# Own buffers for three x blocks, an earlier page table, and another order for the samples' projections

## The edit

Blocks 2, 3 and 31 get buffers that nothing else holds (31's is free after the last chunk of conditioning), and block 32 takes the second buffer. Blocks 2 and 3 are issued with 0 and 1. The page table and the partitions' numbers come among the first small loads, and the index is computed in the setup. Behind stage 7 the samples' rows stand ahead of the last squares on PE, with the layer norm's rows second; the transposition of the samples' keys and the bound follow the squares, and the spatial gate of the samples comes after the bound's input. The constants of the samples are loaded as soon as the samples' columns are there, and the gathers wait for the u product and not for the whole chain.

```diff
+        x4 += [A1[:, c:c + 2048].bitcast(F32).rearrange("p (a c) -> p a c", a=4) for c in (32768, 34816, 47328)]
...
-        xbuf = [i % 4 for i in range(31)] + [0, 1]
+        xbuf = [0, 1, 4, 5] + [i % 4 for i in range(4, 31)] + [6, 1]
...
-        idx = xn[3][:, 320:448].bitcast(I32)
-        ptb = xn[3][:, 768:896].bitcast(I32)
+        idx, ptb = [A1[:, c:c + 128].bitcast(I32) for c in (51584, 51712)]
...
 # TensorE, after the eight stages
-            for j in range(4):
-                squares(('K', 7, j), 7 * 16 + j * 4)
-            for hh in range(2):
-                squares(('Q', 7, hh), 128 + 56 + hh * 4)
...
             rows('ks', hT, 512, 0, 32)
-            bank = fill('ksT').bitcast(BF16)
...
+            rows('lns', hT, 2048, 0, 32)
             rows('vs', hT, 1024, 0, 32)
             for s in range(4):
                 rows(('vs', s), hT, 1024, s * 8, (s + 1) * 8)
...
-            rows('lns', hT, 2048, 0, 32)
+
+            for j in range(4):
+                squares(('K', 7, j), 7 * 16 + j * 4)
+            for hh in range(2):
+                squares(('Q', 7, hh), 128 + 56 + hh * 4)
+            bank = fill('ksT').bitcast(BF16)
...
+            bank = fill('bound')
+            pe.wait_ge(*v_g8.at('most'))
+            pe.transpose(bank[0:2, 0:128], mxq[:, 0:2], idf[:]).then_inc(*banks.done('bound'))
             bank = fill('sgs')
...
 # ScalarE
+                if key == 'ks':
+                    ln_squares('lns', 32)
+                    ln_root('lns', 32, 0)
...
 # VectorE
+            dve.tensor_scalar(idx, ptb, 32.0, sm2[:, 0:1], ALU.mult, ALU.add).then_inc(*v_s.inc('idx'))
...
+            ln_sums('lns', 32, 0)
+            squares(('K', 7, 0))
+            squares(('K', 7, 1))
             for s in range(4):
+                if s == 2:
+                    dve.wait_ge(*d_stg[2].at(29))
+                    ln_rows('lns', 32, 0, vln)
...
 # GpSimd
             pool.wait_ge(*v_s.at('idx'))
-            pool.wait_ge(*banks.ready('lns'))
+            pool.wait_ge(*banks.ready('us'))
...
 # SyncE
-                if i in (2, 3):
+                if i in (6, 7):
                     sp.wait_ge(*banks.gone(('ada', 2)))
-                if i >= 4:
-                    sp.wait_ge(*v_st.at(('xn', i - 4 if i < 31 else i - 3)))
+                elif i == 31:
+                    sp.wait_ge(*banks.gone(('ada', 11)))
+                elif i >= 4:
+                    sp.wait_ge(*v_st.at(('xn', i - 4 if i < 31 else 29)))
...
-            x_load(0)
-            x_load(1)
+            for i in range(4):
+                x_load(i)
...
-            for i in range(2, 8):
+            for i in range(4, 8):
                 x_load(i)
...
-                    x_load(g * 4 + 8 + j if g < 6 else g * 4 + 7 + j)
+                    if g < 6 or (g, j) == (6, 0):
+                        x_load(g * 4 + 8 + j)
...
-                if g < 5:
+                if g < 6:
                     x_load(g * 4 + 11)
...
+            sp.wait_ge(*v_hT.at('sample'))
+            for out, in_ in ((b31r, sb31_in.to_broadcast([128, 64])), (SBT.rearrange("p r c -> p (r c)"), sbias_in),
+                             (SBN[0:8, :], snew_in), (dsl[0:64, :], dsel_in)):
+                sp.dma_start(out=out, in_=in_).then_inc(*d_sc.inc())
...
-            sp.wait_ge(*banks.gone('negC'))
-            for out, in_ in ((ptb, pt_in), (sm2[:, 0:1], pidx_in), (b31r, sb31_in.to_broadcast([128, 64])),
-                             (SBT.rearrange("p r c -> p (r c)"), sbias_in), (SBN[0:8, :], snew_in), (dsl[0:64, :], dsel_in), (blkm, blk_in)):
-                sp.dma_start(out=out, in_=in_).then_inc(*d_sc.inc())
+            sp.wait_ge(*p_nsq.at(('Q', 7, 1)))
+            sp.dma_start(out=blkm, in_=blk_in).then_inc(*d_sc.inc())
```

More of the change, by code:

```diff
@@ L431, in build_program @@
         d_bac = [dsig("b_ada%d_in" % i) for i in range(2)]
-        d_xt = [dsig("x_%d_in" % i) for i in range(4)]
+        d_xt = [dsig("x_%d_in" % i) for i in range(7)]
         d_wach = [dsig("w_ada%d_in" % i) for i in range(4)]
@@ L636, in tensor @@
                 mm.then_inc(*banks.done(key))
-            rows('lns', hT, 2048, 0, 32)
+            for j in range(4):
[3 more added lines that the diff above has]
+            bank = fill('ksT').bitcast(BF16)
+            pe.wait_ge(*banks.gone('ks'))
+            for h in range(4):
+                mm = pe.transpose(bank[:, h * 32:(h + 1) * 32], k16[0:32, h * 128:(h + 1) * 128], idb[0:32, 0:32])
+            mm.then_inc(*banks.done('ksT'))
+            bank = fill('bound')
+            pe.wait_ge(*v_g8.at('most'))
+            pe.transpose(bank[0:2, 0:128], mxq[:, 0:2], idf[:]).then_inc(*banks.done('bound'))
             bank = fill('sgs')
@@ L642, in tensor @@
             mm.then_inc(*banks.done('sgs'))
-            bank = fill('bound')
-            pe.wait_ge(*v_g8.at('most'))
-            pe.transpose(bank[0:2, 0:128], mxq[:, 0:2], idf[:]).then_inc(*banks.done('bound'))
             bank = fill('negC')
@@ L1024, in scalar @@
                 e.then_inc(*(banks.out(key) if i else a_row.inc('ks')))
-            ln_squares('lns', 32)
-            ln_root('lns', 32, 0)
+                if key == 'ks':
+                    ln_squares('lns', 32)
+                    ln_root('lns', 32, 0)
             def probs(j):
@@ L1333, in vector @@
                     ada(5 + 2 * g)
[L1334 to L1337, removed]
             dve.memset(VS[:, :, :, 128:129], 1.0).then_inc(*v_g8.inc('ones'))
@@ L1342, in vector @@
             dve.tensor_copy(k16[0:32, :], banks.ap('ks')[0:32, :]).then_inc(*banks.out('ks'))
-            dve.wait_ge(*banks.ready('ksT'))
-            dve.tensor_copy(SK[:], banks.ap('ksT').bitcast(BF16)[:, 0:128].rearrange("p (h t) -> p h t", h=4)).then_inc(*banks.out('ksT'))
+            ln_sums('lns', 32, 0)
+            squares(('K', 7, 0))
+            squares(('K', 7, 1))
             for s in range(4):
+                if s == 2:
+                    dve.wait_ge(*d_stg[2].at(29))
+                    ln_rows('lns', 32, 0, vln)
                 dve.wait_ge(*banks.ready(('vs', s)))
@@ L1350, in vector @@
                 dve.tensor_copy(dst, banks.ap(key)[:, 0:128].rearrange("p (h t) -> p h t", h=4)).then_inc(*banks.out(key))
-            dve.wait_ge(*d_stg[2].at(29))
-            ln_sums('lns', 32, 0)
-            ln_rows('lns', 32, 0, vln)
+            for j in range(2, 4):
+                squares(('K', 7, j))
+            for hh in range(2):
+                squares(('Q', 7, hh))
             dve.wait_ge(*d_gsg.end())
@@ L1360, in vector @@
             dve.tensor_copy(vlb[0:32, :], vln).then_inc(*v_g8.inc('vlb'))
-            dve.wait_ge(*banks.ready('sgs'))
-            dve.wait_ge(*v_hT.at('sample'))
-            dve.tensor_tensor(gtmp[:, 0:128], banks.ap('sgs')[:, 0:128], bsSB[:], ALU.add).then_inc(*banks.out('sgs'))
-            dve.wait_ge(*banks.gone('sgs'))
-            dve.tensor_tensor(SGS[:], gtmp[:, 0:128].rearrange("p (g t) -> p g t", g=4), us, ALU.mult)
             dve.wait_ge(*p_nsq.at(('Q', 7, 1)))
@@ L1370, in vector @@
             dve.tensor_reduce(mxq[:, 1:2], bNorm[:, 128:192], AX.X, ALU.max).then_inc(*v_g8.inc('most'))
+            dve.wait_ge(*banks.ready('ksT'))
+            dve.tensor_copy(SK[:], banks.ap('ksT').bitcast(BF16)[:, 0:128].rearrange("p (h t) -> p h t", h=4)).then_inc(*banks.out('ksT'))
             dve.wait_ge(*banks.ready('bound'))
@@ L1377, in vector @@
             dve.tensor_copy(negC, banks.ap('negC')[:, 0:1]).then_inc(*banks.out('negC'))
+            dve.wait_ge(*banks.ready('sgs'))
+            dve.wait_ge(*v_hT.at('sample'))
+            dve.tensor_tensor(gtmp[:, 0:128], banks.ap('sgs')[:, 0:128], bsSB[:], ALU.add).then_inc(*banks.out('sgs'))
+            dve.wait_ge(*banks.gone('sgs'))
+            dve.tensor_tensor(SGS[:], gtmp[:, 0:128].rearrange("p (g t) -> p g t", g=4), us, ALU.mult)
             dve.wait_ge(*d_sc.end())
-            dve.tensor_scalar(idx, ptb, 32.0, sm2[:, 0:1], ALU.mult, ALU.add).then_inc(*v_s.inc('idx'))
             bb = b31r.rearrange("p (a c) -> p a c", a=1)
@@ L1969, in sync @@
                 sp.dma_start(out=out, in_=in_).then_inc(*d_boot.inc())
-            x_load(0)
-            x_load(1)
+            for i in range(4):
+                x_load(i)
             for out, in_ in ((su0, biasg), (su1, maskg), (sml[:, 12:16], b31_in.to_broadcast([128, 4])), (lamt, lam4.to_broadcast([128, 256])),
-                             (sml[:, 8:9], gsub_in), (su3[:, 0:512], wsT_in), (su3[:, 512:640], tril_in), (su3[0:32, 640:768], wsS_in),
+                             (sml[:, 8:9], gsub_in), (ptb, pt_in), (sm2[:, 0:1], pidx_in), (su3[:, 0:512], wsT_in), (su3[:, 512:640], tril_in), (su3[0:32, 640:768], wsS_in),
                              (su3[0:32, 768:800], trilS_in), (bsSB[:], bsS_in.to_broadcast([128, 128])), (brB[:], br_in.to_broadcast([128, 20])),
```

## The program it belongs to

```python
h = rmsnorm(x) * (1 + sc1) + sh1           # sc1, sh1 from silu(c) @ w_ada + b_ada
z = h @ p['w_in']
q, k, v, u, vs = split(z)                  # new k and v rows are outputs too
past_k = cache_k[page_table, l]            # samples: 64 pages of 128 keys per sequence
past_v = cache_v[page_table, l]
o = attend(q, k, v, lam)                   # two softmax maps per head, minus lam times the second
vs = layernorm(vs.reshape(B, T, N_SG_GROUPS, SG_CH), p['g_sg_ln'], p['b_sg_ln'])
sg = u * spatial_gate(vs, p['w_s'], p['b_s'])
m = concatenate([o, sg]) @ p['w_o']
x = x + g1 * m
h = rmsnorm(x) * (1 + sc2) + sh2
x = x + g2 * hier_moe(h, p)                # top 1 of 4 groups, top 2 of 4 experts in it
```

## Baseline

| | |
|---|---|
| median of 3 runs | 1868.9 us (1865.39 to 1876.83) |
| profiled execution, its own time | 1874.45 us |
| span of its slowest core (core 5) | 1872.9 us |
| spans of the 8 cores | 1805.5 to 1872.9 us |
| PE busy | 1246.1 us (67%) |
| DVE busy | 773.3 us (41%) |
| ACT busy | 724.9 us (39%) |
| PE idle for the turn of x blocks, first 500 us | 77.7 us, longest 32.3 us |

### Its profile

How to read it: one execution, slowest core, us unless ns; L and a number is a source line. 1 busy time by engine, 2 the same in 40 slices (tenths; PEclk the granted TensorE clock), 3 DMA queues, 4 the chain that set the end, 5 groups by cost and what they waited for, 6 DMA issues and landing times.

```text
span 1872.9 us, 30385 instructions; the slowest of 8 cores (1805.5 to 1872.9 us)
## 1 busy us (share of the span) xinstructions
PE 1246.1 (67%) x10480; PEld 731.3 (39%) x10480; DVE 773.3 (41%) x1728; ACT 724.9 (39%) x1026; POOL 330.1 (18%) x374
## 2 busy tenths in 40 slices
PE   2178978848478787777875876875167879878200
PEld 0144545534355465465454532333133334434000
DVE  0155645525323332334253566664422223222477
ACT  1243433322376576576655642342011222212233
POOL 1000000000222222322231210000112223221331
PEclk8588989879688888898978887897588989988655
DMA  9956977964599999999999974499386677776683
GB/s 172 194 119 114 169 139 112 158 93 97 92 148 153 146 153 141 152 146 151 148 167 150 146 131 116 125 174 178 120 294 199 236 236 231 230 257 232 244 260 133
DMA packets 88440, 311.59 MB, mean 166 GB/s; under 512 B 15539, under 2 KB 36224, under 8 KB 83809
## 3 DMA queue, kind: packets, MB, share of 16 engines
q0 software_dynamic: 51744, 223.65, 66.3%
q1 hardware_dynamic: 36550, 86.00, 13.8%
HBM read 490.56 MB, written 101.10 MB: 316 GB/s over the span
## 4 chain that ended last, share of the span: by engine, by line
PE 37%; DMA 31%; DVE 13%; issue 9%; ACT 8%; POOL 1%; DVEq 1%; SPq 0%; ACTq 0%; another core or an unknown queue 0%; POOLq 0%
DMA s_A<-wbscr,s_A 8%; DMA s_A<-cache_v,s_xn 4%; PE pb L531 4%; PE pb L679 4%; DMA s_A<-xp 4%; PE pb L878 3%; DMA vp<-s_W 3%; PE pb L698 3%; PE pb L538 3%; PE pb L905 3%; PE pb L885 3%; PE pb L662 3%; DMA s_W<-cache_k,s_xn 2%; DMA s_W<-h2scr,s_A 2%; PE pb L735 2%
## 5 line engine op out<-in xcount | busy, mean ns | idle before, releaser
L1034 ACT ACTIVATE s_W<-pb,s_cst 128x1024 bf16<-128x1024 f32 (+1 forms) x288 | 304.4, 1066 | 170.6 <-PE pb L662 169.6
L679 PE MATMUL pb<-s_A,s_W 128*128 128x129 bf16 x2176 | 199.4, 239 | 29.6 <-DVE s_W L1424 12.7
L679 PEld LDWEIGHTS pb<-s_A,s_W 128*128 128x128 bf16 x2176 | 140.8, 105 | 101.0 <-issue 97.9
L878 PE MATMUL pb<-s_A,s_W 128*128 128x512 bf16 x384 | 108.6, 434 | 61.5 <-DMA s_A<-wbscr,s_A 60.5
L1748 DVE TENSOR_TENSOR s_W<-s_W,pb 128x512 bf16<-128x512 f32 x48 | 33.0, 688 | 277.3 <-PE pb L885 277.3
L531 PE MATMUL pb<-s_A,s_W 128*128 128x512 bf16 (+2 forms) x568 | 137.5, 400 | 2.9 <-ACT s_W L957 2.9
L662 PE MATMUL pb<-s_A 64*128 64x256 bf16 (+1 forms) x1152 | 122.4, 293 | 2.9 <-issue 2.9
L1453 DVE COPY s_A<-pb 128x1024 bf16<-128x1024 bf16 x64 | 44.2, 690 | 163.1 <-PE pb L698 154.8
L1810 POOL DMA_DIRECT2D wbscr<-w_exp x64 | 33.8, 528 | 388.7 <-ACT s_A L998 174.0
L538 PE MATMUL pb<-s_W,s_A 128*128 128x256 bf16 x768 | 102.1, 294 | 0.0
L1900 POOL DMA_INDIRECT s_A<-wbscr,s_A x48 | 48.2, 1004 | 289.2 <-PE pb L905 235.3
(11 more groups left out here) (331 smaller groups left out, 2166.8 us busy)
## 6 DMA issues: line engine op xcount, KB each, us to landing
wbscr<-w_exp POOLq DMA_DIRECT2D x64, 768.0 KB, 22.8
yscr<-s_W SPq DMA_DIRECT2D x48, 512.0 KB, 4.4
s_A<-xp SPq DMA_DIRECT2D x31, 512.0 KB, 17.5
s_A<-w_ada POOLq DMA_DIRECT2D x12, 1024.0 KB, 19.3
s_xt<-xp SPq DMA_DIRECT2D x17, 512.0 KB, 10.7
yp<-s_A SPq DMA_DIRECT2D x16, 512.0 KB, 5.9
s_A<-w_in POOLq DMA_DIRECT2D x8, 640.0 KB, 60.8
kp<-s_W SPq DMA_DIRECT2D x16, 256.0 KB, 6.3
```

The costliest lines, as they stand in the source:

```text
L679: mm = pe.matmul(acc[:, m * 129:(m + 1) * 129], PT[j % 4][:, m * 2 + pos, qb * 128:(qb + 1) * 128], VS[:, _pblk(u, pos), h, 0:129], start= ...
L878: mm = pe.matmul(bG[i % 2], xT[i % 2][:, dk, :], WST[i % 4][:, dk * 512:(dk + 1) * 512], start=(dk == 0), stop=(dk == 7))
L1034: act.activation(PT[j % 4][:, :, col0:256], ps[:, :, col0:256], AF.Exp, bias=negC, scale=0.125).then_inc(*a_p.inc(j))
```

## A guess before measuring

The prediction took the DMA engines as the bound from the twelfth slice on, with earlier gathers passed on nearly whole. Gains of 11, 17 and 17 us sum to 45 us, from 1868.9 to 1825 us, range 1806 to 1850.

## On the chip

New time over old: 0.9721, so faster.

The kernel takes 1821.3 us (median of 5 runs, 1815.3 to 1859.6) against 1868.9 us before. The ratio is 0.9721, with a 95% interval of 0.9677 to 0.9765, or 52 us less (44 to 60). On another chip, beside its own runs of the kernel before, the ratio was 0.9721 again (0.9675 to 0.9768; 1814.1 against 1865.0 us).

The account below looks back on a forecast made before the run.

Parts of the forecast that it names:

- an earlier start is passed on nearly whole: Projection stage, before the DMA engines become the bound: page gathers starting earlier should shorten the run by nearly that much.
- the 45 us forecast: Whole kernel: 11 us at the first projection, 17 us at stage 7's turn and 17 us before attention.
- the start's term: First projection: x blocks 2 and 3 loaded early, input weights then the bound, start near 90 against 101.1, 11 us.
- the tail's: Behind stage 7: gathers at 461 against 487.4, attention near 475 against 494.7; 17 of 20 us kept.
- the way named to a slower time: Early x loads delay weights, gathers meet expert copies, saturated queues take longer; about 1890 us; slower outcome given 0.04.
- Block 31: Stage 7's turn: PE's 25 us idle goes, but a v store limits the gain to 17 us.
- The landing: Store freeing the buffer for stage 7's second k row: lands near 404, against 421.4 before, from stores of 29 to 30 us.
- a new wait: Behind stage 7: the samples' key row meets stage 7's v store before it has landed; 17 of 20 us kept.

## Review

### Why the prediction was right, and where its steps missed

**The main cause.** The change makes the gathers of the cache start about 45 us sooner, and what follows is no longer than it was. In the median of the cores the first gather was issued at 433.9 us in place of 478.4. From the first to the last gather it took 594.1 us in place of 593.1, and from there to the end 767.3 in place of 774.2, a difference within what the other kernels show (765.4 to 775.6). Eight kernels were traced in which the first gather lay anywhere from 431 to 478 us; in seven of them the gathers lasted 591.7 to 594.1 us in the median of the eight cores, while the DMA engines stood at nine tenths or more. This is what the prediction rested on (an earlier start is passed on nearly whole), and the runs show it. The forecast was 1825 us, and 1821.3 were measured; the 45 us forecast lie inside the interval of the measured gain (44 to 60 us). That the sum is so close is partly luck: the start's term was up to 3 us too large, the tail's 5 to 7 too small. That the saturated queues would take longer, the way named to a slower time, did not happen with the full change.

**The start: 11 us forecast, 8 to 11 measured.** The first projection had waited for x blocks 2 and 3 and the setup behind them, and was to wait for the input weights instead. That was right: with the two blocks put back it started at 102.4 us again, as in the kernel before (102.1). With the change it started at 94.1 in one trace and 91.2 in another, so the forecast of 11 us is met in the second and missed by 3 in the first. I had counted only blocks 2 and 3 as ahead of the weights. With early homes, blocks 4 to 7 are issued earlier too (on core 1 from 44.2 and 54.9 us, before from 49.2 and 72.6), and the last weights landed 82.2 to 90.4 us after issue in place of 74.8 to 82.5. With blocks 4 to 7 held back the longest landing was 73.5 to 80.2 us, and the projection started at 86.8. On core 1, the slowest of the profiled run, the change brought only 2.6 us (102.3 to 99.7), in the second trace 8.8 (93.5). The Trainium skill states in "DMA: Bandwidth & Descriptors", section "Issuing engines are not separate DMA queues", that loads from different engines run on the same 16 DMA engines and interleave; the x loads of SP that slow the weights of GpSimd agree with it.

**Block 31: 17 us forecast, and about that measured, by another road.** The prediction held that PE's wait of 25 us would go, but that stage 7's second k row would then wait for a v store, taken as landing some 29 us after its issue. On core 1 that store was issued at 369.4 and landed 23.8 us later, at 393.2, and the second k row was copied at 394.0 without a wait for it. Over the eight cores the wait came on two, 5.4 us on core 0 and 2.0 on core 7:

```profile
384.40 0.60 ACT L989 ACTIVATE s_W<-pb 128x512 f32<-128x512 f32 x1 [5.38 <-DMA vp<-s_W]
```

The landing is the step that failed; I had taken 29 to 30 us from two other stores as a fixed latency. The gain from the gate product of stage 5 to that of stage 6 (the last work of a stage on PE) is nevertheless 16 us in the median (55.5 to 39.4 us), since the wait for the block was not the same everywhere before: 18 to 22 us on four cores, under 7 on the other four. On core 1 it is 22.4 us. With the block put back alone that stretch took 58.1 us, and 15 to 16 of the 19 us added were still there at the first and the last gather. The kernel took 1830.9 us, a ratio of 0.9813 against 0.9721, which is 17 us (about 15 us either side, from both intervals).

**The tail: 17 us forecast, 22 measured at the start of attention and 24 at the gathers.** The tail is what lies between stage 7's gate product and attention. From that product to the first step of attention on PE it was 50.1 us and is 28.0; to the first gather 43.6 and now 19.8. With the whole tail put back it was 49.9 and 44.1, and the kernel took 1833.2 and 1841.9 us in two runs, beside 1863.9 of the kernel before. I had worked out 20 us for attention and 26 for the gathers, and kept 17 for a new wait. The last gather followed the gathers (21 us later with the tail back), so what counted was the gathers' start, and the term was too small by some 5 to 7 us. The new wait that I had allowed for is there: on core 1 the samples' key row waited 12.85 us for stage 7's v store. On the three cores where that wait was at most 2.4 us the first gather was issued 14.8 us behind the gate product, on the other five (waits of 9.6 to 17.6 us) 19.0 to 23.3.

**What in the tail does it.** Neither half is enough. With the page table alone moved late the first gather came 28.0 us behind the gate product, and with the page table alone moved early 27.6, against 19.8 with both and 44.1 with neither. The early table alone gave part of its gain back: the gathers then took 601.5 us in place of some 593, because the samples' other constants, loaded behind the first eight gathers, were there only 13 us after issue on core 0 and held the samples' steps until 467.8. The ninth gather needs a buffer that these steps free, and it came 30.6 us behind the first in place of 10.5. To the last gather it was 614.5 us from the gate product with the full change, 618.7 with the table late, 628.5 with the table alone and 636.9 with neither; other kernels with the full tail lie at 611.1 to 613.3, the changed kernel's second trace at 618.2 on four cores, so each is good to a few us. Of 22 us the table is worth 4 to 8 and the order, with the constants' early load in it, 14 to 18. How much of the latter is the rows' order and how much the constants' load was not tried apart. "DMA: Bandwidth & Descriptors" of the Trainium skill says in "Queues, rings and completion order" that each DMA engine takes turns between the queue rows that have work, a packet at a time. This case shows only that the same small load took 3.31 us in the kernel before, with no gather ahead of it, and some 13 us behind eight; no run here shows the packets' turns.

### What to carry to other kernels

- Where one stream of transfers keeps the DMA engines full for hundreds of microseconds, find what lets its first transfer go. Here the first gather came 44.5 us sooner and the last 45.1. Look at its first consumers too: small loads that they need must be issued ahead of the stream, or part of the gain is lost (behind the gathers they cost 20 us at the ninth gather and 8 at the last).
- Several reasons can hold the same start. The page table late put the first gather 8.2 us back and the order with the other loads put back 7.8, both together 24.3: judge such parts by putting back both and each.
- A buffer of one's own for a block takes away the wait for the buffer, and it also issues the load, and those behind it, earlier. Ask what those bytes then run beside.

### What the runs showed of the hardware

- The latency of a 256 KB store under load is no constant. On the chain it was 29 to 30 us twice before, and 24.9 and 25.4 us after, yet one of stage 6, issued 24.6 us ahead of its buffer's next use, landed in 23.8 and cost no wait.
- The eight loads of the input weights (640 KB each) were issued by 9.0 us in all kernels. With x blocks 4 to 7 held back the last landed 73.5 to 80.2 us after issue, without that 82.2 to 90.4 (78.8 to 84.2 on cores 0 to 3 of a second trace).
- 128 gathers of the cache took 591.7 to 594.1 us in the median of the eight cores in seven kernels, within half a per cent, whenever they began (585.7 to 601.5 on single cores; 598.2 in the median of cores 0 to 3 of the changed kernel's second trace).
- A small constant took 3.31 us in the chain of waits with no gather ahead of it, 7.89 behind three, and 11 to 15 us behind eight.
